# Differential and chunked attention: which engine reads the results, and how the transposed weights are grouped

### Which function is being tuned?

```python
def differential_attention(q, k, v, t5_bias, lam):     # 4 heads, 2 maps of 64, values of 128
    ...
        p = jax.nn.softmax(logits, axis=-1)
        w = p[:, :, 0] - lam * p[:, :, 1]
        return jnp.einsum('bhqk,bhkd->bhqd', w, v32)
    ...
    yd = rmsnorm(yd, diff_subln) * (1.0 - lam_init)

def chunked_rel_attention(q, k, v, rel_bias):          # 4 heads of 64, a band of 9 chunks of 64 keys
    ...
    p = jax.nn.softmax(logits, axis=-1)
    y = jnp.einsum('bhnqk,bhnkd->bhnqd', p, vb.astype(jnp.float32))
```

### Which lines change?

In the differential stage the result is read from PSUM by ScalarE, once scaled by 1/sum into `yd` and once more squared with its sum into `yd_ss`; VectorE's read, its square and its sum go. The scaling of the sum to the mean (`yd_ms`) goes from VectorE to GpSimd. Both groups of transposed weights are copied by ScalarE. VectorE waits for the read before it overwrites `inv`, and ScalarE for the merge before it overwrites `yd`. In the chunked stage a unit's transposed weights lie in two groups of half the blocks each (five are three and two, four are two and two, three are two and one, two are one and one) instead of four and the rest.

```diff
--- before.py
+++ after.py
@@ -346,7 +346,8 @@
             def groups(self, r):
 
                 n = self.keys(self.tile(r))[1]
-                return [list(range(g, min(g + 4, n))) for g in range(0, n, 4)]
+                step = max(1, (n + 1) // 2) if self.kind == "ca" else 4
+                return [list(range(g, min(g + step, n))) for g in range(0, n, step)]
 
             def group_no(self, g, r):
 
@@ -675,8 +676,8 @@
                     before, per = a.group_no(g, r)
 
                     pe.wait_ge(a.s[f"pt_sb{g}"], p * per + (before + 1))
-                    for c in tiles:
-                        last = pe.transpose(psum[:, 4 + g, (c % 4) * P:(c % 4 + 1) * P], weights[:, c * P:(c + 1) * P],
+                    for i, c in enumerate(tiles):
+                        last = pe.transpose(psum[:, 4 + g, i * P:(i + 1) * P], weights[:, c * P:(c + 1) * P],
                                             ident[:, :])
                     last.then_inc(a.s[f"pt{g}"], 1)
 
@@ -693,8 +694,8 @@
                 for g, tiles in enumerate(groups):
                     before, per = a.group_no(g, r)
                     pe.wait_ge(a.s[f"pt_sb{g}"], p * per + (before + 2))
-                    for c in tiles:
-                        last = pe.matmul(psum[:, 6, 0:P], pt_sb[:, g, (c % 4) * P:(c % 4 + 1) * P],
+                    for i, c in enumerate(tiles):
+                        last = pe.matmul(psum[:, 6, 0:P], pt_sb[:, g, i * P:(i + 1) * P],
                                          v[:, first + c, :], start=(c == 0), stop=(c == n - 1))
                 last.then_inc(a.s["o_ready"], 1)
 
@@ -894,6 +895,7 @@
             for a in (SB, DF, CA):
                 act.sem_inc(a.s["pt_sb0"], 1)
             act.sem_inc(SBS["o_read"], 1)
+            act.sem_inc(DFS["o_read"], 1)
             act.sem_inc(c_mT_act, 1)
             act.sem_inc(y_act, 1)
 
@@ -951,6 +953,24 @@
                 w = len(a.groups(r)[0]) * P
                 act.wait_ge(a.s["pt0"], p * per + (before + 1 + per))
                 act.copy(pt_sb[:, 0, 0:w], psum[:, 4, 0:w]).then_inc(a.s["pt_sb0"], 1)
+
+            def copy_pt1(a, p, r):
+
+                if len(a.groups(r)) < 2:
+                    return
+                before, per = a.group_no(1, r)
+                w = len(a.groups(r)[1]) * P
+                act.wait_ge(a.s["pt1"], p * per + (before + 1 + per))
+                act.copy(pt_sb[:, 1, 0:w], psum[:, 5, 0:w]).then_inc(a.s["pt_sb1"], 1)
+
+            def df_read(p, t):
+
+                if p * T + t >= 4:
+                    act.wait_ge(DFS["merged_ready"], p * T + (t - 3))
+                act.wait_ge(DFS["o_ready"], p * T + (t + 1))
+                act.activation(yd[:, t % 4, :], psum[:, 6, 0:P], ACT.Copy, scale=inv[:, t % 4, 0:1])
+                act.activation(yd_junk[:, :], psum[:, 6, 0:P], ACT.Square, scale=inv[:, t % 4, 0:1],
+                               accum_out=yd_ss[:, t % 4:t % 4 + 1]).then_inc(DFS["o_read"], 1)
 
             def exp_rows(a, p, u, slot, stat, m):
 
@@ -1019,9 +1039,12 @@
             def df_pair(p):
                 j = DF.first + p
                 late(j, -1)
-                for s in range(T + 2):
-                    if s >= 2:
+                for s in range(T + 3):
+                    if s >= 3:
+                        df_read(p, s - 3)
+                    if 2 <= s < T + 2:
                         copy_pt0(DF, p, s - 2)
+                        copy_pt1(DF, p, s - 2)
                     early(j, s)
                     if s == T:
                         next_qk(DF, p)
@@ -1173,7 +1196,8 @@
                 dve.sem_inc(a.s["pt_sb1"], 1)
                 dve.sem_inc(a.s["z_read"], 2)
             for a in (DF, CA):
-                dve.sem_inc(a.s["o_read"], 1)
+                if a is CA:
+                    dve.sem_inc(a.s["o_read"], 1)
             dve.sem_inc(c_mT_dve, 1)
             dve.sem_inc(c_h2, 2)
             dve.sem_inc(c_logits, 1)
@@ -1337,6 +1361,9 @@
 
                 st = t % 4
                 dve.wait_ge(DFS["summed"], p * DF.units + (2 * t + 2))
+                if p * T + t >= 4:
+
+                    dve.wait_ge(DFS["o_read"], p * T + (t - 2))
                 dve.reciprocal(inv[:, st, :], total[:, st, :]).then_inc(DFS["inverse"], 1)
                 dve.wait_ge(DFS["inverse"], p * 2 * T + (2 * t + 1))
                 dve.tensor_scalar(mix[:, st:st + 1], inv[:, st, 1:2], total[:, st, 0:1], neg_lam[:, :], ALU.mult,
@@ -1346,21 +1373,6 @@
                 dve.wait_ge(DFS["inverse"], p * 2 * T + (2 * t + 2))
                 dve.scalar_tensor_tensor(work[:, buf, 0:w], work[:, buf + 1, 0:w], mix[:, st:st + 1], work[:, buf, 0:w],
                                          ALU.mult, ALU.add).then_inc(DFS["p_ready"], 1)
-
-            def df_read(p, t):
-
-                dve.wait_ge(DFS["o_ready"], p * T + (t + 1))
-                dve.tensor_scalar(yd[:, t % 4, :], psum[:, 6, 0:P], inv[:, t % 4, 0:1], None, ALU.mult) \
-                    .then_inc(DFS["o_read"], 1)
-
-            def df_square(p, t):
-                dve.wait_ge(DFS["o_read"], p * T + (t + 2))
-                dve.tensor_tensor_reduce(out=yd_junk[:, :], in0=yd[:, t % 4, :], in1=yd[:, t % 4, :], scale=1.0,
-                                         scalar=0.0, op0=ALU.mult, op1=ALU.add,
-                                         accum_out=yd_ss[:, t % 4:t % 4 + 1]).then_inc(DFS["yd_ss_ready"], 1)
-                dve.wait_ge(DFS["yd_ss_ready"], p * T + (t + 1))
-                dve.tensor_scalar(yd_ms[:, t % 4:t % 4 + 1], yd_ss[:, t % 4:t % 4 + 1], 1.0 / P, EPS, ALU.mult,
-                                  ALU.add).then_inc(DFS["yd_ms_ready"], 1)
 
             def df_merge(p, t):
                 dve.wait_ge(DFS["yd_rstd_ready"], p * T + (t + 1))
@@ -1374,10 +1386,6 @@
                 mask_bias(DF, p, [bias])
                 dve.wait_ge(DFS["bias_ready"], p + 1)
                 for s in range(T + 5):
-                    if 3 <= s < T + 3:
-                        df_read(p, s - 3)
-                    if 2 <= s < T + 2:
-                        copy_pt1(DF, p, s - 2)
                     if 1 <= s <= T:
                         df_mix(p, s - 1)
                     if s < T:
@@ -1388,8 +1396,6 @@
                     if s == T + 1:
                         next_qk(DF, p)
                     mean_squares(DF.first + p, s)
-                    if 3 <= s < T + 3:
-                        df_square(p, s - 3)
                     if s >= 5:
                         df_merge(p, s - 5)
 
@@ -1770,6 +1776,9 @@
                     square_tiles(j, s)
                     if 3 <= s < T + 3:
                         t = s - 3
+                        pool.wait_ge(DFS["o_read"], p * T + (t + 2))
+                        pool.tensor_scalar(yd_ms[:, t % 4:t % 4 + 1], yd_ss[:, t % 4:t % 4 + 1], 1.0 / P, EPS, ALU.mult,
+                                           ALU.add).then_inc(DFS["yd_ms_ready"], 1)
                         pool.wait_ge(DFS["yd_ms_ready"], p * T + (t + 1))
                         pool.tensor_tensor(yd_rstd[:, t % 4:t % 4 + 1], yd_ms[:, t % 4:t % 4 + 1], mhalf[:, 0:1],
                                            ALU.pow).then_inc(DFS["yd_rstd_ready"], 1)
```

### What does the profiler show before the change?

One profiled execution on the slowest core, in us unless ns is written; L12 is line 12 of the kernel. 1 busy time (PEld: TensorE's weight loads), 2 busy tenths in 40 slices (PEclk: granted clock), 3 DMA queues, 4 the chain that ended last, 5 costly groups with the idle time before them and its releaser, 6 DMA issues.

```text
span 1521.5 us, 21048 instructions
## 1 busy us (share of the span) xinstructions
PE 1313.4 (86%) x7148; PEld 1131.1 (74%) x7148; DVE 995.7 (65%) x1293; ACT 826.0 (54%) x1030; POOL 456.0 (30%) x426
## 2 busy tenths in 40 slices
PE   4889898988989898799926999999999999999970
PEld 4878897877878787678825887787777777777860
DVE  3356667365474724533376888888888888788855
ACT  4357576344352424511124777777777777777740
POOL 2410142244353421011001334433344434342420
PEclk9989999999999998999957999999999999999995
DMA  6210101020201102030143999999999999999948
GB/s 175 71 42 1 42 1 42 1 56 1 56 18 42 32 1 112 2 138 28 42 179 128 352 369 352 362 366 353 361 366 370 345 373 366 352 357 348 390 152 336
DMA packets 88020, 284.54 MB, mean 187 GB/s; under 512 B 14741, under 2 KB 39573, under 8 KB 70045
## 3 DMA queue, kind: packets, MB, share of 16 engines
q1 hardware_dynamic: 76588, 262.82, 47.4%
q0 software_dynamic: 10224, 16.80, 3.1%
q10 hardware_dynamic: 1152, 4.19, 0.7%
HBM read 277.46 MB, written 26.77 MB: 200 GB/s over the span
## 4 chain that ended last, share of the span: by engine, by line
PE 52%; DMA 15%; DVE 13%; issue 10%; ACT 8%; POOL 1%; SPq 0%; DVEq 0%; POOLq 0%; ACTq 0%
PE psum L575 40%; DMA arena<-in_expert_w_gate_dram 13%; PE psum L697 5%; ACT unit_hi_w L1108 4%; DVE xT_lo L1617 2%; PE psum L666 2%; PE psum L679 2%; DVE unit_lo_w L1528 2%; PE psum L564 1%; DVE arena L1277 1%; ACT arena L960 1%; PE psum L787 1%; DVE arena L1347 1%; DVE arena L1677 1%; ACT w_hi_r L907 1%
## 5 line engine op out<-in xcount | busy, mean ns | idle before, releaser
L1528 DVE TENSOR_TENSOR unit_lo_w<-arena,unit_hi_w 128x2048 fp32r<-128x2048 f32 x210 | 478.2, 2288 | 110.0 <-ACT unit_hi_w L1108 109.4
L1108 ACT CAST unit_hi_w<-arena 128x2048 fp32r<-128x2048 f32 x210 | 401.5, 1914 | 149.1 <-DMA arena<-in_expert_w_down_dram 76.5
L575 PE MATMUL psum<-unit_hi_w,xT_hi 128*128 128x512 f32 x560 | 223.9, 400 | 33.0 <-DVE xT_lo L1617 30.5
L575 PE MATMUL psum<-unit_hi_w,xT_lo 128*128 128x512 f32 x560 | 220.0, 393 | 0.0
L575 PE MATMUL psum<-unit_lo_w,xT_hi 128*128 128x512 f32 x560 | 219.8, 392 | 0.0
L575 PE MATMUL psum<-w_hi_r,aT_hi 128*128 128x384 f32 x512 | 179.5, 351 | 17.5 <-DVE w_lo_r L399 10.1
L575 PE MATMUL psum<-w_lo_r,aT_hi 128*128 128x384 f32 x512 | 173.3, 338 | 0.0
L575 PE MATMUL psum<-w_hi_r,aT_lo 128*128 128x384 f32 x512 | 173.2, 338 | 0.0
L1824 POOL DMA_INDIRECT arena<-f_rows,tok_col x36 | 75.0, 2085 | 306.9 <-issue 280.1
L697 PE MATMUL psum<-arena 128*128 128x128 f32 x816 | 121.6, 297 | 39.0 <-ACT arena L953 32.5
L1277 DVE CUSTOM_DVE_ANT_0 arena<-psum,arena 128x640 f32<-128x640 f32 (+7 forms) x96 | 66.9, 721 | 132.4 <-PE psum L666 127.4
(11 more groups left out here) (207 smaller groups left out, 2338.7 us busy)
## 6 DMA issues: line engine op xcount, KB each, us to landing
arena<-in_expert_w_gate_dram SPq DMA_DIRECT2D x70, 1024.0 KB, 6.9
arena<-in_expert_w_up_dram SPq DMA_DIRECT2D x70, 1024.0 KB, 6.8
arena<-in_expert_w_down_dram SPq DMA_DIRECT2D x70, 1024.0 KB, 7.4
arena<-in_w_in_dram SPq DMA_DIRECT2D x17, 512.0 KB, 5.2
arena<-y_rows SPq DMA_DIRECT2D x8, 1024.0 KB, 10.2
arena<-in_x_dram SPq DMA_DIRECT2D x8, 512.0 KB, 6.5
w_out_in<-in_w_out_dram SPq DMA_DIRECT2D x1, 4096.0 KB, 12.8
arena<-in_x_dram SPq DMA_DIRECT2D x2, 2048.0 KB, 10.5
```

Of the source, the lines that this page charges most:

```text
L575: last = pe.matmul(out, lhs, rhs, start=start and n == 0, stop=stop and n == 3 * len(pairs) - 1)
L1108: act.copy(unit_hi_w[u][:, :, :], unit_in[u]).then_inc(unit_hi, 1)
L1528: dve.tensor_tensor(unit_lo_w[u][:, :, :], unit_in[u], unit_hi_w[u][:, :, :].bitcast(F32), ALU.subtract) \
```

### How long did it take before?

| | |
|---|---|
| median of 3 runs | 1525.18 us (1521.23 to 1530.14) |
| the profiled execution | 1523.24 us, its span 1521.5 us |
| busy: PE, DVE, ACT, POOL | 1313.4 (86%), 995.7 (65%), 826.0 (54%), 456.0 (30%) us |
| the four DF jobs | about 265 to 550 us of the span |
| the two CA jobs | about 550 to 645 us of the span |

### What did the forecast say?

TensorE was taken as busy most of the differential stage, losing about 15 us there and 13.7 us in the chunked stage to waits; 0 to -2 us and -3 us made about -4 of 1525.2, so 1521 us, range 1513 to 1529.

### What happened to the run time?

New time over old: 0.9961, so close to no change.

| | before | after |
|---|---|---|
| median of 20 runs each | 1524.71 us (1521.23 to 1530.14) | 1519.70 us (1511.64 to 1522.22) |
| ratio | | 0.9961, 95% interval 0.9951 to 0.9970 |
| the profiled execution: time, span | 1523.24, 1521.5 us | 1520.57, 1518.8 us |

A forecast was written before the change was run, and what follows sets the result against it.

The forecast's parts named there:

- the differential stage: Sum of the differential stage: about 0 to -2 us, with 1.5 us gained and 1.5 given back per pair.
- the chunked stage: Chunked stage: an earlier, shorter ScalarE copy of group 0, with VectorE's copy beside it, gives -3 us.
- given back: Differential stage, per pair: two reads and a second copy in ScalarE's queue ahead of the exponentials cost 1.5 us.
- The gain on the other side: End of each differential pair: the last results' 1.98 us wait for VectorE's read goes, taken as 1.5 us gained.
- The middle of a job: Middle of a differential pair: VectorE's saved work fills its wait for ScalarE's exponentials, at most 2 us over four pairs.
- 18 steps: Chunked stage: some 18 steps have nothing else to hide the copy, each gaining 0.1 to 0.3 us: -3 us.
- The rival that did not come: Differential steps: ScalarE sets them, late exponentials delay p, 2 us or more per pair, 1531 us; no chance of its own.

### Why the total came out as predicted, and its terms did not

**What gave the time.** The change is 5.9 us faster by the ratio 0.9961 (4.6 to 7.5 us). The cause is the place of one operation: the square of the differential result, 128x128, in VectorE's queue at the end of each differential job. With the square alone moved to ScalarE the four differential jobs took 259.4 us instead of 268.2 and the kernel was 0.75% faster (0.53 to 0.98%); with the read of the result alone moved they took 266.7 us and the kernel showed no difference.

It cost in two ways. In three of the four jobs it took 2.43 to 2.45 us instead of 0.28, beside GpSimd's split of the next weights, and the read of a result that TensorE needed came after it (in the fourth the mix ahead of it was held, for 3.49 us). And GpSimd, which takes the root of each squared sum before it goes on to its splits, waited 3.37 us for the square of the tile before, so that its first two splits began 53.3 us into the job and its last one, which the next projection needs, ended at 62.3. In every trace with the square on ScalarE they began at 51.0 to 51.2 us and the last ended at 59.9 to 60.1. The traces do not part these two costs into microseconds. With two of GpSimd's three splits left out no square took over 0.30 us, which shows that it was the splits that held it.

**The total.** Forecast was 4 us less, 1521 us; measured were 1519.7 us. It is within the range, but by luck, with misses that partly cancelled: the differential stage was put at 0 to -2 us and gave -7.8, the chunked stage was put at -3 us and gave nothing in this pair of traces, and the experts, which the change does not touch, took 4.4 us longer in the trace after.

**The step that failed in the differential stage.** The forecast saw the wait of 1.98 us for the read behind the square and took its end for 1.5 us a job. Against it, it set 1.5 us a job given back, because ScalarE's queue got two reads and a second copy. Both terms were mis-sized. At full clock a job took 64.96 us instead of 66.78, 1.8 us less and not 0 to 0.5. What is given back shows against the kernel with the square alone on ScalarE: in jobs that had the same 3.4 us at half clock at the same place, 65.5 us for 64.8, so 0.7 us. Of this the read with its square straight from PSUM costs 0.6 us; the second copy costs nothing there, and 0.4 us at full clock (65.0 for 64.5 with it put back on VectorE). So some 0.4 to 0.7 us is given back, not 1.5. TensorE did wait longer for ScalarE's copies, 16.8 us over the stage for 8.4, but this waiting replaced other waiting: up to the mix of tile 7, which sets when the last transposes can begin, none of the events compared moved by more than 0.2 us against before.

The gain on the other side was put too low. In the third job 1.06 us came by the last results and 0.8 us more because the next projection followed them at once, where it had waited 0.51 us for GpSimd's last split.

**What was not followed.** The forecast treated the long square as a wait for one read. It had a second follower: GpSimd takes the root after VectorE's square and scaling, and its splits of the next weights come after the root. That held for the short square of the tile before as well. Moving only the read shows this: GpSimd's first splits still began at 53.1 us, the last results came sooner, the next projection waited 1.06 us for the last split, and a job gained 0.15 us (66.78 to 66.63, both at full clock).

**The middle of a job.** That VectorE's saved work there gives next to nothing, since it filled the wait for the exponentials, is what the trace of the whole change shows: up to the results of tile 6 the third job takes the same time within 0.2 us, though VectorE is busy for 32.7 us of it instead of 39.1. It does not hold with the square alone moved: there the results of tile 5 started 50.2 us into the job, for 50.6 before and 50.8 after the whole change. So a little was to be had in the middle, and ScalarE's reads took it back.

**The chunked stage.** The forecast gave smaller first groups 0.1 to 0.3 us in each of 18 steps, together 3 us. The size of a step was right: in units with nothing to hide the copy, 2.56 us became 2.34. Of these 0.22 us, 0.10 is the shorter copy, as forecast, and 0.12 its earlier start, put at 0.2. The count of 18 such steps was not: with the groups alone changed the last results came 1.4 us earlier, about six steps' worth, and half of that was lost before the output product. The rest was hidden, or the copy of the second group, which VectorE begins only after its read of the previous result, came last instead; the runs don't tell which. In the kernel after, even that doesn't show against before: 120.3 us to the output product for 119.8. TensorE's granted clock stood at 0.50 for longer in that trace's second chunked job (17.1 us for 13.7), and the second merged tile's eight transposes took 1.94 us instead of 1.06, with the clock at 0.50 where it had been 1.00 just before. Against a kernel with the old groups whose clock also stood at 0.50 for 17.1 us at the same place, the last results came 1.4 us earlier and the output product 0.6 us. So the groups gave about 1 us, under a clock that took as much away. Why the clock fell for longer there isn't settled, nor whether it does in every run.

**The rival that did not come.** The strongest way to a slower kernel was held to be ScalarE as the engine that sets the differential steps, its late exponentials costing 2 us or more in each job, with 1531 us in all. They were not late enough to delay the mix of tile 7 by more than 0.2 us.

**Why VectorE was held.** In every one of these traces the VectorE operations that ran long beside the split have two tensors in SBUF: the square 2.43 us, the mix of 128x1024 1.97 to 3.49 (1.28 alone), the merge up to 2.07 (0.34 alone). Those with an input in PSUM did not: the biased logits took 1.22 us as ever, the split of k 1.27 us while GpSimd worked, the copy of group 1 0.56 us. And GpSimd's own two splits took 5.67 us together beside the held mix, 2.37 each alone. The Trainium skill says in its GPSIMD Engine Reference, Key points, that GpSimd shares its SBUF interfaces with VectorE and contends with instructions that have two SBUF inputs; by that rule these are the operations that wait, and the traces agree (2.43 us for 0.28 with both inputs in SBUF, 1.22 us unchanged with one in PSUM).

### What carries over to other kernels?

Where VectorE shares a stretch with a long GpSimd operation, look for short VectorE operations with two SBUF tensors whose duration is ten times their usual one, and ask what stands behind them in the queue, on every branch. Ask too which engine waits for such an operation when it is not long at all: here GpSimd stood idle for 3.37 us behind a square of 0.29 us that came late in VectorE's queue, and its next work began 2.3 us later for it. Moving the one operation to an engine that has slack can give more than moving several: here the square alone gave what the whole change gave. When engines overlap, neither the idle time ahead of a group nor a queue's added work is a gain or a loss by itself: follow one job from its first to its next first event and compare offsets, and compare jobs whose granted clock fell at the same place or not at all.

### What was not expected of the hardware?

- A VectorE operation of 128x128 with two SBUF tensors took 2.43 us instead of 0.28 beside GpSimd's operations of 128x1024, 2.37 us each. The times fit a hold that lasts to the end of the other engine's running operation, whatever the held one's own size (the held square ended 0.14 us after GpSimd's running split, a held mix 1.07 us after it); no run varied GpSimd's size to show it.
- It also goes the other way: GpSimd's scaling of 128x1 took 1.05 us instead of 0.19 where VectorE's mix was held beside it.
- ScalarE's reads of 128x128 from PSUM took 0.35 to 0.42 us each, and the sum another 0.19 to 0.26, more than the 0.27 of its plain copy of that size from which they had been estimated. As they overlap, the copy behind the two reads started 0.6 us after the first of them.
